# A token mixer's projection in six sections instead of four, its convolution's transfers on another queue, its attention slots dealt by product time

## The chip, the cores and the metric

The kernel runs on one core of a Trainium2 chip. The metric is the time of one execution on the device, in microseconds. The engines are named as the profile names them: PE (TensorE, with PEld for its weight loads), DVE (VectorE), ACT (ScalarE), POOL (GpSimd), and SP (SyncE), which here does nothing but issue transfers and wait. A `q` behind an engine's name (SPq, ACTq, POOLq) is the part of it that issues instructions.

## The reference

One step of a streaming encoder with 2048 new frames and 64 frames of a running stream, 1024 features, one layer. All is float32.

```python
x = layer_norm(x, ln_in_g, ln_in_b)
gq, gk, gv, gr, glow, sq, sk, sv, cb, cc, ch = split_cols(x @ w_in)
# group A: gated linear attention, 4 heads, blocked by 64 frames
lg = log_sigmoid(glow @ w_gate_up + b_gate) / 16
S, go = gla_seq(S0, gq / 8, gk, gv, lg)        # state S carried from chunk to chunk
go = go * rsqrt(mean(go * go) + eps) * gla_norm_g * silu(gr)
# group B: stick-breaking attention on sq, sk, sv
# group C: short gated convolution
co = cb * causal_conv3(cc * ch)                # 256 channels, two columns of state carried
x = LN(alpha * x + concat(go, so, co) @ w_out)
x = LN(alpha * x + relu(x @ w_up)**2 @ w_down)
```

## The kernel before, in words

There are two stages with a barrier between them. `phase_head` does the input norm, the projection `x @ w_in`, the gated linear attention and the convolution; `phase_tail` does the stick-breaking attention, the output product and the feed-forward part. Only `phase_head` is touched by the change.

**The projection.** Frames are cut into four groups g = 0 to 3 of 512, 512, 512 and 576 frames. For one group x lies transposed in SBUF (`xh`, `xl`: a high and a low part, so that three fast products make one float32 product, L111 to L113). An "F" step makes 128 columns of the projection for all frames of the group, features on partitions, and stores them to `zt_dram`; a group has 17 of them, in the order: low-rank gate, attention's k, q and r (F0 to F8), the convolution's three inputs (F9 to F14), stick-breaking's q (F15, F16). A "T" step makes 256 columns for one tile of 128 frames, frames on partitions; a group has four kinds, p = 0 and 1 (attention's v, to `gv_dram`), p = 2 and 3 (stick-breaking's k and v). A group's order is T0, T1, F0 to F16, T2, T3. A "turn" step transposes one tile of x by eight PE transposes (L848) and splits it on ACT (L530) and DVE (L671). F and T steps take weights from a ring of four, which SP loads (L446, L449), ACT copies (L537) and DVE subtracts (L676), in the order of the steps.

**The gated linear attention ("GLA").** It goes by nine groups of frames (eight of 256, and the 64 of the stream). What a group can do before the state reaches it is its "ahead" part: loads from `zt_dram` (L465 to L470), gates (L889), and eight level products (L903, L910), each of which waits for the DVE copy of the one before it (L756, L762). Then come its two tiles, the "body": load of v (L477), `k_turn` (L920), `kv` (L936), `intra` and `inter` (L947, L963), `state` (DVE L775), `sums` (L974), and the gated result, which SP stores (L483).

**The convolution.** Eighteen pieces (nine groups of frames by two halves of the channels) share one buffer `cin`. SP loads three inputs (`c_load`, L492), POOL computes (L813 to L829), SP waits for POOL and stores (L501), and only when that store has landed are the next three loads issued. The last two pieces also load two columns of state (L496), and four pieces store two columns (L505).

**What sets the order.** A planner writes one list of steps, `order`, and every engine walks this same list and does its share of each step, waiting on semaphores. The planner walks the projection's steps (`dense`) and hands out GLA slots in between: one slot (a piece of a body and a piece of an ahead part together) behind each F step and behind every second T step; convolutions from two steps behind F14 on, one a step. What is left when the projection's list has ended is put behind it:

```python
        drained = True
        while True:
            took = take_slot()
            if conv_put < len(conv):
                order += [("c_load", conv_put), ("conv", conv_put)]
                conv_put += 1
            elif not took:
                break
```

A weight load that stands behind a convolution in the list is issued by SP only after SP's wait for that convolution.

## Time and profile before

| | us |
|---|---|
| median of 3 runs | 3136.07 |
| the runs | 3127.56 to 3136.89 |
| the profiled execution: time | 3133.53 |
| the profiled execution: span from its first to its last instruction | 3131.8 |
| PE busy | 2756.6 (88% of the span) |
| DVE busy | 1501.9 (48%) |
| ACT busy | 1065.7 (34%) |
| POOL busy | 266.5 (9%) |
| granted clock of TensorE, mean | 0.931 |

Times in the rows are microseconds from the span's start. A row of a timeline gives the start, the duration, engine, line, operation, destination and sources, and in brackets how long the engine had been idle and what released it. `phase_head` takes the first 977 us, `phase_tail` the rest.

### The profile page before, as it was taken

Reading aid. Unit: us, or ns where it says so; the run is one execution under the profiler, and the core shown is the slowest. Engines: PE = TensorE matmul, PEld = TensorE weight load, DVE = VectorE, ACT = ScalarE, POOL = GpSimd, SP = SyncE. Lnnn points to the kernel's source line nnn. Section 1 sums busy time; section 2 is a strip of 40 time slices with the busy share of each in tenths; the row PEclk is TensorE's granted clock in tenths of the full one; section 3 lists DMA queues with packets and bytes.
Section 4 is the critical chain, followed back from the end, with each engine's and each line's share of the span. In section 5 each row is a group of like instructions: output and inputs, shape, how many; then the busy total and the mean of one; then the engine's idle time right before and its main releaser. Section 6 shows DMA issues by size and latency. Waiting matters only on the chain. (4 is left out here: it accounts for less than half of the span.)

```text
span 3131.8 us, 40707 instructions
## 1 busy us (share of the span) xinstructions
PE 2756.6 (88%) x14670; PEld 2328.9 (74%) x14670; DVE 1501.9 (48%) x2346; ACT 1065.7 (34%) x1768; POOL 266.5 (9%) x285
## 2 busy tenths in 40 slices
PE   5989989899733367999999999999999988999997
PEld 4778787799722355888877888877888866888885
DVE  3446545643433546666556644445644424522224
ACT  1334333333212433444442434443434322322221
POOL 0030020200300001000001100001100000000000
PEclk9989999999855578999999999999999999999998
DMA  4635454343314754666665766665766554545452
GB/s 135 192 117 168 142 165 147 119 126 118 94 30 133 223 165 136 200 214 211 193 209 165 242 193 224 195 206 187 231 206 216 178 174 143 181 157 161 151 172 98
DMA packets 430004, 525.84 MB, mean 168 GB/s; under 512 B 31312, under 2 KB 305152, under 8 KB 429808
## 3 DMA queue, kind: packets, MB, share of 16 engines
q1 hardware_dynamic: 408592, 497.14, 50.2%
q10 hardware_dynamic: 21216, 26.10, 2.4%
q8 instruction: 122, 2.00, 0.3%
q14 instruction: 74, 0.61, 0.1%
HBM read 422.34 MB, written 100.80 MB: 167 GB/s over the span
## 5 line engine op out<-in xcount | busy, mean ns | idle before, releaser
L111 PE MATMUL p_ps_u<-p_xh,p_wh 128*128 128x512 f32 (+1 forms) x1280 | 453.4, 354 | 5.3 <-DVE p_xl L1614 5.3
L112 PE MATMUL p_ps_u<-p_xh,p_wl 128*128 128x512 f32 (+1 forms) x1280 | 451.9, 353 | 0.0
L113 PE MATMUL p_ps_u<-p_xl,p_wh 128*128 128x512 f32 (+1 forms) x1280 | 451.8, 353 | 0.0
L1563 DVE SCALAR_TENSOR_TENSOR p_res<-p_res,p_ps_d 128x512 f32<-128x512 f32 (+1 forms) x340 | 232.1, 685 | 451.4 <-PE p_ps_d L113 445.6
L111 PE MATMUL p_ps_d<-p_wh,p_hh 128*128 128x512 f32 (+1 forms) x1088 | 432.3, 397 | 15.4 <-DVE p_res L1563 13.2
L112 PE MATMUL p_ps_d<-p_wh,p_hl 128*128 128x512 f32 (+1 forms) x1088 | 428.5, 394 | 0.0
L113 PE MATMUL p_ps_d<-p_wl,p_hh 128*128 128x512 f32 (+1 forms) x1088 | 428.2, 394 | 0.0
L1472 ACT ACTIVATE p_wh<-p_wst 128x1024 fp32r<-128x1024 f32 x288 | 294.0, 1049 | 278.8 <-PE p_ps_d L113 219.6
L1621 DVE TENSOR_TENSOR p_r<-p_r 128x512 f32<-128x512 f32 (+1 forms) x160 | 95.8, 599 | 461.4 <-ACT p_hh L1502 461.2
L676 DVE TENSOR_TENSOR p_wl<-p_wst,p_wh 128x1024 fp32r<-128x1024 f32 x96 | 118.0, 1236 | 356.1 <-ACT p_wh L537 355.8
L1495 ACT ACTIVATE p_r<-p_ps_u 128x512 f32<-128x512 f32 (+1 forms) x160 | 83.8, 524 | 578.9 <-PE p_ps_u L113 578.9
L111 PEld LDWEIGHTS p_ps_u<-p_xh,p_wh 128*128 128x128 f32 x1280 | 241.7, 189 | 35.6 <-DVE p_xl L1614 6.2
L113 PEld LDWEIGHTS p_ps_u<-p_xl,p_wh 128*128 128x128 f32 x1280 | 241.4, 189 | 31.2
L112 PEld LDWEIGHTS p_ps_u<-p_xh,p_wl 128*128 128x128 f32 x1280 | 241.5, 189 | 28.5
L111 PEld LDWEIGHTS p_ps_d<-p_wh,p_hh 128*128 128x128 f32 (+1 forms) x1088 | 203.5, 187 | 65.5 <-DVE p_res L1563 18.0
L113 PEld LDWEIGHTS p_ps_d<-p_wl,p_hh 128*128 128x128 f32 (+1 forms) x1088 | 203.1, 187 | 48.0
L112 PEld LDWEIGHTS p_ps_d<-p_wh,p_hl 128*128 128x128 f32 (+1 forms) x1088 | 203.6, 187 | 43.8
L111 PE MATMUL p_ps_m<-p_xh,p_wh 128*128 128x512 f32 (+1 forms) x640 | 234.0, 366 | 0.0
L112 PE MATMUL p_ps_m<-p_xh,p_wl 128*128 128x512 f32 (+1 forms) x640 | 228.6, 357 | 0.0
L113 PE MATMUL p_ps_m<-p_xl,p_wh 128*128 128x512 f32 (+1 forms) x640 | 228.4, 357 | 0.0
L1703 POOL TENSOR_TENSOR p_aw<-p_sg,p_keep 128x512 f32<-128x512 f32 (+2 forms) x84 | 89.9, 1070 | 1367.6 <-DVE p_keep L1659 1367.6
L111 PE MATMUL p_ps_m<-p_wh,p_xh 128*128 128x256 f32 (+1 forms) x544 | 165.1, 303 | 41.4 <-DVE p_xl L671 18.8
(154 smaller groups left out, 4748.5 us busy)
## 6 DMA issues: line engine op xcount, KB each, us to landing
p_wl<-wlo_scratch SPq DMA_DIRECT2D x216, 512.0 KB, 5.2
p_wst<-in_w_up SPq DMA_DIRECT2D x128, 512.0 KB, 5.8
p_wst<-in_w_down SPq DMA_DIRECT2D x128, 512.0 KB, 5.0
p_wst<-in_w_in SPq DMA_DIRECT2D x96, 512.0 KB, 3.9
wlo_scratch<-p_wl SPq DMA_DIRECT2D x72, 512.0 KB, 3.5
p_kk<-ks_scratch SPq DMA_DIRECT2D x84, 256.0 KB, 5.8
p_vv<-vs_scratch SPq DMA_DIRECT2D x84, 256.0 KB, 4.5
p_wst<-in_w_out SPq DMA_DIRECT2D x32, 512.0 KB, 5.9
```

The source lines that it names most:

```text
L111: pe.matmul(out, lhs_hi, rhs_hi, start=first, stop=False, skip_group_check=skip)
L112: pe.matmul(out, lhs_lo, rhs_hi, start=False, stop=False, skip_group_check=skip)
L113: return pe.matmul(out, lhs_hi, rhs_lo, start=False, stop=last, skip_group_check=skip)
L676: dve.tensor_tensor(wl[:, u % WRING, :], wst[:, u % WSTG, :], wh[:, u % WRING, :].bitcast(F32), ALU.subtract).then_inc(wlo_done, 1)
L1472: act.activation(wh[:, u % WRING, :], wst[:, u % WSTG, :], ACT.Copy).then_inc(whi_done, 1)
L1495: act.activation(r[:, i % 2, :cc], ps_u[:, i % 2, :cc], ACT.Relu).then_inc(relu_done, 1)
L1563: dve.scalar_tensor_tensor(out=acc, in0=acc, scalar=scale, in1=ps_d[:c, d % DB, :], op0=ALU.mult, op1=ALU.add).then_inc(d_free, 1)
L1621: dve.tensor_tensor(r[:, i % 2, :cc], r[:, i % 2, :cc], r[:, i % 2, :cc], ALU.mult).then_inc(sq_done, 1)
L1703: pool.tensor_tensor(aw[:m, u % AW, i, :w], sg[:m, n % SIG, :w], keep[:m, n % KEEP, 513 - w:513], ALU.mult).then_inc(a_pool, 1)
```

## The change

**Sections.** `dense` is now written from a list of six sections instead of four groups. Groups 0 and 1 are as before. Then come for groups 2 and 3 only attention's parts (T0, F0 to F8, T1), and after these for groups 2 and 3 the rest (F9 to F16 between T2 and T3). The weights are loaded and split as often as before (96 units). The tiles of groups 2 and 3 are visited twice: in the second visit x is loaded from `xn_dram`, where its normed form was stored in the first, and transposed and split again. That makes 26 turns instead of 17. T1 now stands at the end of its section, and the loads of v wait for its stores. The norms of the next section's tiles are dealt every two F steps instead of every three.

**Slots.** An F step counts 2 and a T step 1, from F8 of group 0 on; slots are handed out so that their number keeps in step with that sum, up to two behind one step.

**Convolution.** Its loads and stores are issued by POOL, in the same order and with the same waits, in the step `conv`; SP has none of them any more. A piece may start right behind F14 of its group.

```diff
@@ -210,40 +210,59 @@
...
+        BOTH, GLA_PART, REST = ([0, 1], list(range(len(fs))), [2, 3]), ([0], list(range(gla_f + 1)), [1]), ([2], list(range(gla_f + 1, len(fs))), [3])
+        sections = [(0, BOTH), (1, BOTH), (2, GLA_PART), (3, GLA_PART), (2, REST), (3, REST)]
+        visits = []
+        for sec, (g, _) in enumerate(sections):
+            again = g in [x for x, _ in sections[:sec]]
+            visits += [dict(sec=sec, t=t, o=o, c=c, again=again) for t, o, c in gtiles[g]]
+        visit_no = {(vt["sec"], vt["t"]): i for i, vt in enumerate(visits)}
+        NORMS = len([vt for vt in visits if not vt["again"]])
...
+        for sec, (g, (first, middle, final)) in enumerate(sections):
+            more = tiles_of(sec + 1) if sec + 1 < len(sections) else []
+            opening = [t_steps(sec, g, p) for p in first]
...
             else:
-                dense += one + two
+                for steps in opening:
+                    dense += steps
+            dense += [("x_load", i) for i in more]
+            for n, f in enumerate(middle):
+                dense.append(("F", sec, g, f, None if fs[f][1] == RANK else weights("F", fs[f][0])))
+                for x, i in enumerate(more):
+                    if not visits[i]["again"]:
+                        if n == min(2 * x, len(middle) - 2):
+                            dense.append(("norm_a", i))
+                        elif n == min(2 * x + 1, len(middle) - 1):
+                            dense.append(("norm_b", i))
+            for p in final:
+                for ti, step in enumerate(t_steps(sec, g, p)):
+                    dense.append(step)
+                    if p == final[-1] and 1 <= ti <= len(more):
+                        dense.append(("turn", more[ti - 1]))
+            dense += [("turn", i) for i in more[len(gtiles[g]) - 1:]]
 
...
@@ -295,32 +314,30 @@
...
+            nonlocal ahead_at, body_at
+            found, a, b = [], ahead_at, body_at
+            if b < NG and a > b and ("T", source(b), 1) in done:
+                found += bodies[b].pop(0)
+                if not bodies[b]:
+                    body_at += 1
+            if a < NG and a <= body_at + 1 and ("F", source(a), gla_f) in done:
+                found += aheads[a].pop(0)
+                if not aheads[a]:
+                    ahead_at += 1
             order.extend(found)
             return bool(found)
...
@@ -330,6 +347,11 @@
                     order.append(("w_load", next_w + WSTG))
                 next_w += 1
 
+
+        n_slots = sum(len(x) for x in aheads) + 2 * len(bodies[-1]) + NG
+        opens = dense.index([x for x in dense if x[:4] == ("F", 0, 0, gla_f)][0]) + 1
+        weight = [{"F": 2, "T": 1}.get(x[0], 0) if i > opens else 0 for i, x in enumerate(dense)]
+        spent = taken = 0
...
@@ -339,65 +361,56 @@
...
+            spent += weight[i]
             if step[0] in ("F", "T"):
                 split_weights(i)
-                dense_at[step[:3] if step[0] == "F" else step[:4]] = len(dense_at)
-                if step[0] == "F" or step[3] % 2 == 1:
-                    take_slot()
-                ready = [dense_at.get(("F", min(t // 512, 3), conv_f), len(dense_at)) for x, t, cnt in conv]
-                if conv_put < len(conv) and ready[conv_put] + 2 <= len(dense_at):
-                    order += [("c_load", conv_put), ("conv", conv_put)]
+                for n in range(2):
+                    if taken + n < n_slots * spent / sum(weight) and (n == 0 or taken + 1.5 < n_slots * spent / sum(weight)):
+                        taken += take_slot()
+                done.add(("F",) + step[2:4] if step[0] == "F" else ("T",) + step[2:4] if step[4] == len(gtiles[step[2]]) - 1 else None)
+                if conv_put < len(conv) and ("F", min(conv[conv_put][1] // 512, 3), conv_f) in done:
+                    order.append(("conv", conv_put))
                     conv_put += 1
-        drained = True
-        while True:
-            took = take_slot()
+        while take_slot() or conv_put < len(conv):
             if conv_put < len(conv):
-                order += [("c_load", conv_put), ("conv", conv_put)]
+                order.append(("conv", conv_put))
                 conv_put += 1
-            elif not took:
-                break
-        assert next_w == len(wunits) and body == NG
+        assert next_w == len(wunits) and body_at == NG
 
 
...
@@ -417,12 +430,17 @@
         def _(sp):
             for what, *at in order:
                 if what == "x_load":
-                    t = at[0]
-                    if t >= XS:
-                        sp.wait_ge(x_hi, 2 * (t - XS + 1))
-                        sp.wait_ge(x_lo, 2 * (t - XS + 1))
-                        sp.wait_ge(xn_out[t % XS], 16 * (t // XS))
-                    sp.dma_start(xs[:TILES[t][1], t % XS, :], x_tile(t)).then_inc(x_in[t % XS], 16)
+                    i = at[0]
+                    vt, sl = visits[i], i % XS
+                    if i >= XS:
+                        sp.wait_ge(x_hi, 2 * (i - XS + 1))
+                        sp.wait_ge(x_lo, 2 * (i - XS + 1))
+                        sp.wait_ge(xn_out[sl], 16 * len(range(sl, min(i, NORMS), XS)))
+                    t0 = TILES[vt["t"]][0]
+                    if vt["again"]:
+                        sp.wait_ge(xn_out[vt["t"] % XS], 16 * (vt["t"] // XS + 1))
+                    src = xn_dram[t0:t0 + vt["c"], :] if vt["again"] else x_tile(vt["t"])
+                    sp.dma_start(xs[:vt["c"], sl, :], src).then_inc(x_in[sl], 16)
                 elif what == "rows":
                     load_row_broadcast(sp, g_b[:], a["ln_in_g"], rows_in)
                     load_row_broadcast(sp, b_b[:], a["ln_in_b"], rows_in)
...
@@ -472,6 +490,7 @@
                     j = at[0]
                     g, i, m, cs = tiles[j]
                     t = GG[g][0] + i * P
+                    wait_stores(sp, results[("T", source(g), 1)])
                     if j >= VS:
                         wait_tile(sp, j - VS)
                     sp.dma_start(v[:m, j % VS, :], gv_dram[t:t + m, :]).then_inc(v_in[j % VS], 16)
@@ -481,34 +500,10 @@
...
-                elif what == "c_load":
-                    k = at[0]
-                    x, t, cnt = conv[k]
-                    if x == 0:
-                        wait_stores(sp, results_of(min(t // 512, 3), conv_f))
-                    if k:
-                        sp.wait_ge(c_out, 16 * k)
-                    for n, z in enumerate((Z_CC, Z_CH, Z_CB)):
...
@@ -805,6 +797,16 @@
                     k = at[0]
                     x, t, cnt = conv[k]
                     u, y, tmp = cu[:, x, :], cin[:, 1, :cnt], cin[:, 0, :cnt]
+                    if x == 0:
+                        wait_stores(pool, results[("F", min(t // 512, 3), conv_f)])
+                    if k:
+                        pool.wait_ge(c_out, 16 * k)
+                    for n, z in enumerate((Z_CC, Z_CH, Z_CB)):
+                        pool.dma_start(cin[:, n, :cnt], zt_dram[z + P * x:z + P * x + P, t:t + cnt]).then_inc(c_in, 16)
+                    if t == SEQ:
+                        pool.wait_ge(cs_out, 16 * (x + 1))
+                        with nc.allow_non_contiguous_dma(reason="two columns of state"):
+                            pool.dma_start(u[:, 0:2], a["state_conv"][0, 0][:, P * x:P * x + P].rearrange("w p -> p w")).then_inc(c_prev, 16)
                     if k == 0:
                         pool.wait_ge(consts_in, CONSTS)
                     if t == SEQ:
@@ -827,6 +829,14 @@
                     pool.tensor_tensor(y, y, tmp, ALU.add).then_inc(c_y, 1)
                     pool.wait_ge(c_y, 6 * k + 5)
                     pool.tensor_tensor(y, y, cin[:, 2, :cnt], ALU.mult).then_inc(c_y, 1)
+                    pool.wait_ge(c_y, 6 * k + 6)
+                    pool.dma_start(mixt_dram[768 + P * x:768 + P * x + P, t:t + cnt], y).then_inc(c_out, 16)
+                    if t + cnt in (SEQ, T):
+                        dst = a["conv_state_p" if t + cnt == SEQ else "conv_state_s"][0, 0]
+                        with nc.allow_non_contiguous_dma(reason="two columns of state"):
+                            pool.dma_start(dst[:, P * x:P * x + P].rearrange("w p -> p w"), u[:, cnt:cnt + 2]).then_inc(cs_out, 16)
+            pool.wait_ge(cs_out, 64)
+            pool.wait_ge(c_out, 16 * len(conv))
```

PE, in the list of `phase_head`, from the projection's last products to the stage's end, before (`p_ps_m` is the projection's PSUM tile, `p_ps_l`, `p_ps_k`, `p_ps_s`, `p_ps_o` and `p_ps_g` are GLA's):

```order
L113 MATMUL p_ps_m<-p_wl,p_xh 64x256
L910 MATMUL p_ps_l<-p_gq,p_gk 128x128 x4
L920 MATMUL p_ps_k<-p_ident,p_ksf 128x128 x2
L889 MATMUL p_ps_g<-p_glow,p_wgu 128x256 x2
L936 MATMUL p_ps_s<-p_v,p_kt 64x128 x8
L947 MATMUL p_ps_o<-p_att,p_v 128x128 x4
L963 MATMUL p_ps_o<-p_qs,p_st 128x2x64 x2
L920 MATMUL p_ps_k<-p_ident,p_ksf 128x128 x2
L963 MATMUL p_ps_o<-p_qs,p_st 128x2x64 x2
L974 MATMUL p_ps_g<-p_sq,p_ones 128x512
```

The row of `p_ps_l` is group 6's last level product, group 7 follows; the list goes on like this through the stream's group, 48 GLA steps in all behind the last `p_ps_m` product. PE at the same place, now, down to the branch that ends the stage:

```order
L111 MATMUL p_ps_m<-p_wh,p_xh 64x256
L112 MATMUL p_ps_m<-p_wh,p_xl 64x256
L113 MATMUL p_ps_m<-p_wl,p_xh 64x256
L922 MATMUL p_ps_l<-p_gq,p_gk 64x64 x2
L932 MATMUL p_ps_k<-p_ident,p_ksf 64x128 x2
L948 MATMUL p_ps_s<-p_v,p_kt 64x128 x4
L959 MATMUL p_ps_o<-p_att,p_v 128x64 x4
L975 MATMUL p_ps_o<-p_qs,p_st 128x128 x2
L986 MATMUL p_ps_g<-p_sq,p_ones 128x256
```

Six GLA steps are left behind the last product; 42 have moved ahead of it.

SP's queue at the end of the convolutions, before (`p_cin` and `p_cu` are the convolution's buffers, `p_on` GLA's result, `p_v` GLA's v):

```order
L505 DMA out_conv_state_p<-p_cu 128x2x1
L492 DMA p_cin<-zt_scratch 128x64 x3
L496 DMA p_cu<-in_state_conv 128x2x1
L501 DMA mixt_scratch<-p_cin 128x64
L505 DMA out_conv_state_s<-p_cu 128x2x1
L483 DMA mixt_scratch<-p_on 128x4x128
L492 DMA p_cin<-zt_scratch 128x64 x3
L496 DMA p_cu<-in_state_conv 128x2x1
L501 DMA mixt_scratch<-p_cin 128x64
L505 DMA out_conv_state_s<-p_cu 128x2x1
L477 DMA p_v<-gv_scratch 128x512 x2
```

The load of `p_v` on the last row stands behind the last convolution's stores. SP's last rows of the stage, now:

```order
L467 DMA p_wst<-in_w_in 128x4x256 x2
L502 DMA mixt_scratch<-p_on 128x4x128 x2
L496 DMA p_v<-gv_scratch 64x512
L502 DMA mixt_scratch<-p_on 128x4x64
L504 DMA out_gla_state_p<-p_st 128x2x128
L505 DMA out_gla_state_s<-p_st 128x2x128
```

SP has no row of the convolution left. POOL, the last piece of the convolution, now (before, POOL had only the seven arithmetic rows here):

```order
L805 DMA p_cin<-zt_scratch 128x64 x3
L809 DMA p_cu<-in_state_conv 128x2x1
L820 TENSOR_TENSOR p_cu<-p_cin 128x64
L822 TENSOR_SCALAR p_cin<-p_cu,p_cw 128x64
L823 TENSOR_SCALAR p_cin<-p_cu,p_cw 128x64
L825 TENSOR_TENSOR p_cin<-p_cin 128x64
L827 TENSOR_SCALAR p_cin<-p_cu,p_cw 128x64
L829 TENSOR_TENSOR p_cin<-p_cin 128x64
L831 TENSOR_TENSOR p_cin<-p_cin 128x64
L833 DMA mixt_scratch<-p_cin 128x64
L837 DMA out_conv_state_s<-p_cu 128x2x1
```

POOL issues the three input loads, the state's load, the result's store and the state's store itself, and has nothing else behind them in this stage.

## Rows read from the trace of the kernel before

**Rows 1.** the page, part 2, 40 slices of 78.3 us: busy tenths of PE.
```profile
PE   5989989899733367999999999999999988999997
```

**Rows 2.** the stretch behind the projections: us, busy of PE, PEld, DVE, ACT, POOL, clock, DMA.
```profile
838.00:972.00 134.00, 55.73 (x280) 41.36 (x280) 46.85 (x138) 25.89 (x53) 11.56 (x21) 0.61 0.18 35
```

**Rows 3.** PE's timeline after its last projection product: start, us, [idle before <- releaser].
```profile
837.92 1.16 PE L910 MATMUL p_ps_l<-p_gq,p_gk 64*128 64x128 f32 x8
...
899.48 2.30 PE L936 MATMUL p_ps_s<-p_v,p_kt 64*64 64x128 f32 x16 [48.90 <-DMA p_v<-gv_scratch]
...
925.50 1.41 PE L903 MATMUL p_ps_l<-p_qb,p_ex 128*128 128x128 f32 x8 [1.81 <-DVE p_att L756]
```

**Rows 4.** SP's queue of transfers, same stretch: start, us, line, destination<-source.
```profile
888.77 0.43 SPq L505 DMA_DIRECT2D out_conv_state_s<-p_cu  x1
889.25 0.93 SPq L477 DMA_DIRECT2D p_v<-gv_scratch  x2
...
977.04 0.36 SPq L1348 DMA_DIRECT2D p_ident<-in_ident  x1
```

**Rows 5.** POOL's timeline, the last six convolutions, first instruction of each, and two other rows.
```profile
804.52 0.74 POOL L818 TENSOR_TENSOR p_cu<-p_cin 128x256 f32<-128x256 f32 x1 [167.17 <-DMA p_cin<-zt_scratch]
805.36 0.93 POOL L820 TENSOR_SCALAR p_cin<-p_cu,p_cw 128x256 f32<-128x256 f32 x1
...
816.30 0.74 POOL L818 TENSOR_TENSOR p_cu<-p_cin 128x256 f32<-128x256 f32 x1 [4.77 <-DMA p_cin<-zt_scratch]
...
828.75 0.74 POOL L818 TENSOR_TENSOR p_cu<-p_cin 128x256 f32<-128x256 f32 x1 [5.43 <-DMA p_cin<-zt_scratch]
...
851.15 0.72 POOL L818 TENSOR_TENSOR p_cu<-p_cin 128x256 f32<-128x256 f32 x1 [16.13 <-DMA p_cin<-zt_scratch]
...
870.12 0.32 POOL L818 TENSOR_TENSOR p_cu<-p_cin 128x64 f32<-128x64 f32 x1 [12.10 <-DMA p_cu<-in_state_conv]
...
885.37 0.32 POOL L818 TENSOR_TENSOR p_cu<-p_cin 128x64 f32<-128x64 f32 x1 [12.23 <-DMA p_cu<-in_state_conv]
```

**Rows 6.** SP's queue at a projection's end, 192 to 211 us.
```profile
205.63 0.43 SPq L449 DMA_DIRECT2D p_wst<-in_w_in  x1
```

**Rows 7.** waits from 0 to 840 us: us in total, times, longest.
```profile
PE p_ps_m L111 <- issue: 16.9, 4, 7.0
...
PE p_ps_m L111 <- ACT p_outb L546: 5.7, 2, 3.9
```

**Rows 8.** PE's groups by shape, 0 to 838 us: count | busy us, mean ns.
```profile
L903 PE MATMUL p_ps_l<-p_qb,p_ex 128*128 128x128 f32 x336 | 46.4, 282 | 10.2 <-DVE p_qb L738 7.5 <-DVE p_att L756 2.6
...
L920 PE MATMUL p_ps_k<-p_ident,p_ksf 128*128 128x128 f32 x24 | 4.6, 272 | 0.0
```

**Rows 9.** PE's timeline: a block of 12 transposes of a tile of x.
```profile
626.73 1.65 PE L848 MATMUL p_ps_m<-p_ident,p_xs 128*128 128x128 f32 x12 [0.54 <-DVE p_xl L671]
```

**Rows 10.** PE's timeline, 530 to 540 us: a product that waits for a load.
```profile
533.62 2.25 PE L936 MATMUL p_ps_s<-p_v,p_kt 64*64 64x128 f32 x16 [2.44 <-DMA p_v<-gv_scratch]
```

**Rows 11.** PE's timeline: neighbouring projection products of both kinds.
```profile
759.98 0.29 PE L112 MATMUL p_ps_m<-p_xh,p_wl 128*128 128x288 f32 x1
760.11 0.30 PE L113 MATMUL p_ps_m<-p_xl,p_wh 128*128 128x288 f32 x1
...
836.80 0.28 PE L111 MATMUL p_ps_m<-p_wh,p_xh 128*64 128x256 f32 x1
836.92 0.28 PE L112 MATMUL p_ps_m<-p_wh,p_xl 128*64 128x256 f32 x1
```

**Rows 12.** transfers of 0 to 990 us: count, KB each, median us from issue to landing.
```profile
p_cin<-zt_scratch SPq DMA_DIRECT2D x48, 128.0 KB, 3.2
zt_scratch<-p_outb ACTq DMA_DIRECT2D x32, 144.0 KB, 1.7
...
out_conv_state_s<-p_cu SPq DMA_DIRECT2D x2, 1.0 KB, 8.5
```

**Rows 13.** POOL's timeline at the first convolution of the run.
```profile
184.63 2.04 POOL L820 TENSOR_SCALAR p_cin<-p_cu,p_cw 128x256 f32<-128x256 f32 x1
```

More of the change, by code:

```diff
@@ L211, in weights, with t_steps @@
             return len(wunits) - 1
[L213 removed]
+        def t_steps(sec, g, p):
             u = weights("T", pairs[p], 0)
             weights("T", pairs[p], 1)
[L216 to L246 removed]
@@ new lines, in t_steps @@
+            return [("T", sec, g, p, ti, u) for ti in range(len(gtiles[g]))]
+        BOTH, GLA_PART, REST = ([0, 1], list(range(len(fs))), [2, 3]), ([0], list(range(gla_f + 1)), [1]), ([2], list(range(gla_f + 1, len(fs))), [3])
[4 more added lines that the diff above has]
+            visits += [dict(sec=sec, t=t, o=o, c=c, again=again) for t, o, c in gtiles[g]]
@@ L320, in phase_head @@
             if step[0] == "T":
-                unit_end[step[4]] = unit_end[step[4] + 1] = i
-            elif step[0] == "F" and step[3] is not None:
-                unit_end[step[3]] = i
+                unit_end[step[5]] = unit_end[step[5] + 1] = i
+            elif step[0] == "F" and step[4] is not None:
+                unit_end[step[4]] = i
         def split_weights(i):
@@ L385, in phase_head @@
                     freed.append((x_lo, n_turn))
[L386 removed]
+                turned_by[visits[step[1]]["sec"]] = n_turn
             elif step[0] == "gate":
@@ L396, in wait_stores @@
                     eng.wait_ge(out_st[q], 16 * len(range(q, upto, OUTS)))
-        def results_of(g, f):
-            step = [x for x in order if x[:3] == ("F", g, f)][0]
-            return out_no[step] + len(moving(GROUPS[g][1]))
         def wait_tile(eng, j):
@@ new lines, in _ @@
+                    for n, (o, cnt) in enumerate(moving(GROUPS[g][1]) if what == "F" else [(gtiles[g][at[3]][1], 256)]):
+                        q = (i + n) % OUTS
+                        act.wait_ge(m_mm, m + n + 1)
+                        if i + n >= OUTS:
+                            act.wait_ge(out_st[q], 16 * ((i + n) // OUTS))
+                        act.activation(outb[:rows, q, :cnt], ps_m[:rows, (m + n) % DB, :cnt], ACT.Copy).then_inc(m_out, 1)
+                        act.wait_ge(m_out, i + n + 1)
+                        t = GROUPS[g][0] + o
```

167 lines of the change are left out of this document (55 added, 112 removed).

## The prediction

> **What bounds the kernel now.** I read the page's 40 slices first: PE is busy nearly everywhere but in slices 11 to 15, some 390 us in which it is busy three to seven tenths [rows 1]. The second view, the busy time of the stretch behind the projection, shows how little is done there: in 134 us PE is busy 55.7, DVE 46.9, ACT 25.9, POOL 11.6, and the granted clock is 0.61, more time at 1.2 than at 2.4 GHz [rows 2]. The third, PE's timeline, shows what that work is: the last projection product ends at 837.9, then come only GLA steps, 48 of them, with one wait of 48.9 us for a load of v, and short waits of 1.8 us for DVE [rows 3]. SP's queue says why v was late: it went out at 889.25, directly behind the store of the last convolution at 888.77; the next stage's first transfer goes out at 977.04 [rows 4]. So from 837.9 to 977.0, 139 us, the end of the first stage is a chain of GLA and convolution with nothing beside it. POOL's timeline gives the pace of the convolution: the last six pieces begin at 804.52, 816.30, 828.75, 851.15, 870.12 and 885.37, and POOL mostly waits for their loads [rows 5]. The second stage has no instruction changed; I take its 2154.8 us (3131.8 - 977.0) as they are, cold start of PE included, since PE is nearly idle ahead of it in both versions.
>
> **The projection's end, E.** It moves by five things.
> 1. Weight loads no longer stand behind the convolution. At 205.63 a weight load went out only after POOL's piece was stored [rows 6], and PE stood still; the waits of this kind sum to 16.9 us (PE on its queue) and 5.7 us (PE on ACT, which was itself waiting for weights) [rows 7]. All 22.6 us go. What is late next is DVE's split of the same weights, which is up to four units ahead.
> 2. 42 of the 48 GLA steps now lie between products. GLA's eight kinds of PE groups were busy 133.3 us for 134 steps up to 838 us (first and last of the eight in [rows 8]), so 1.0 us a step; eight of the 42 are the stream's of half the size, 0.5 us. 34 x 1.0 + 8 x 0.5 = +38 us. PE pays that in full; the DVE and ACT work of these steps (about 47 and 26 us) hides under it, since DVE is at half load.
> 3. Nine more turns of eight transposes. Twelve take 1.65 us [rows 9], so 1.1 us each: +9.9. Their ACT and DVE halves (about 1 us each) and nine loads of 512 KB lie beside products.
> 4. Slots stand closer. At seven places two level products now follow each other with no projection product between, and PE waits for DVE's copy, 1.8 us at worst [rows 3]: +12.6. At about four more places than before a load of v or of gates is used one T step (2.9 us) later, not two; such a wait is 2.4 us [rows 10]: +9.8.
> 5. Less lies behind the norms, since they are dealt sooner; the trace shows no wait of PE that I could price, so nothing.
>
> E = 837.9 - 22.6 + 38.0 + 9.9 + 22.4 = 885.6 us.
>
> **GLA no longer ends the stage.** Six stream steps are left at 1.0 us [rows 8], a wait for v of 2.4 [rows 10], about 2 us of ACT and DVE between them, the result's store and the states' at 1.7 us each [rows 12], 1 us for the barrier: 15 us. By GLA alone the next stage would start at 900.6.
>
> **The convolution's six last pieces now end it.** They need F14 of group 3 (the last input's last half), which in the new list is followed by only two F steps, five T steps and 13 GLA steps. Products of 288 columns start 0.13 us apart, those of 256 columns 0.12 [rows 11]: 2 x 48 x 0.133 = 12.8, 5 x 24 x 0.12 = 14.4, GLA 6 x 1.0 + 7 x 0.5 + 1.8 = 11.3. So F14 ends 38.5 us ahead of E, at 847.1. From there the chain goes, at SP's prices:
> - ACT's copy and issue 1.0, store 1.7, loads 3.2 [rows 12]: 5.9;
> - piece to piece 11.8, 12.5, then 22.4, 19.0, 15.3 [rows 5]. The 22.4 had SP's loads of gates ahead of the piece; I take 15, above 12.5 because 256 elements of four bytes are stored before it;
> - the last piece's arithmetic 3.4 and its state's store 8.5 [rows 5, 12].
>
> Sum 5.9 + 11.8 + 12.5 + 15 + 19.0 + 15.3 + 3.4 + 8.5 = 91.4. With 1 us for the barrier the next stage starts at 847.1 + 91.4 + 1 = 939.5 at SP's prices, 37.5 us sooner than before.
>
> **What a transfer issued by POOL costs.** The trace has none. On this chain there are 30: 18 loads of inputs, 6 stores, 2 loads and 4 stores of state. Below: SP's price or even less, if its queue is shorter for having no other work; I put the lower end at +0, as the chain already has SP's waits without its traffic. Above: +2.04 us each, the longest POOL instruction on such a tile [rows 13]. I take +0.74, what POOL needs for one pass over the tile and the row it is nearest to in kind [rows 5]: 30 x 0.74 = 22.2. So the next stage starts at 961.7, and 15.3 us are gained: 3133.5 - 15.3 = 3118.2. The profiled execution (3133.53, span 3131.8) lies 2.5 us below the median of the runs, 3136.07, and within them; I leave it there and say 3118.
>
> The rows show 0.36 to 0.43 us for an issue by SP and 3.2 us to the landing of an input [rows 4, 6, 12]. The Trainium skill, DMA: Bandwidth & Descriptors, "Latency and other measured facts", says that the first byte comes after about 1 us for a transfer of GpSimd's software path and 0.6 us for the hardware path. By that page the premium would be an estimated 0.4 us each and the time about 3108. Its table "Issuing engine by pattern" speaks against the change: simple loads and stores belong to Sync.
>
> **The rivals.**
> - *The GpSimd queue costs no more than SP's.* Then 3133.5 - 37.5 = 3096. For it: most of each piece's period is landing time, not issue. Against: POOL must end its arithmetic before it can issue, and issue before it can compute. 30%.
> - *The convolution is hidden and GLA ends the stage*, at 900.6: 3133.5 - 76.4 = 3057. It needs six pieces in about 50 us; the shortest period in the trace is 11.8 us, six are 71. 5%.
> - *Slower: the convolution's chain on POOL.* Place: the six last pieces, behind the projection's end. It decides from 37.5 / 30 = 1.25 us a transfer on. POOL's first scaling pass took 2.04 us where the same instruction takes 0.93 elsewhere [rows 5, 13], so something can double its work; at 2.04 us each the stage ends at 939.5 + 61.2 = 1000.7, 23.7 us later than before: 3157. For it: DVE is busier beside these pieces now than before. Against: most of POOL's rows are short. 18%. The Trainium skill, SBUF — State Buffer, "SBUF: two separate sides", has such a rule: a GpSimd transfer cannot write its descriptors while DVE runs a two-port operation. No row here can show it, since POOL issued nothing.
> - *The projection is stretched by as much as the chain gives.* If the dense slots cost 15 us more than item 4 says, E is 900.6 and the time 3133. For it: PE had to wait 48.9 us once for a load, and SP still waits for GLA's result (L483) ahead of weight loads. Against: with a slot behind nearly each F step PE waited only 10.2 us for all 42 level products' operands [rows 8]. 7%.
>
> **How the numbers follow.** The forecast, a premium between 0.4 and 1.1 us, has 40%: 3108 to 3130, and stands for 3118. The low end of the range: no premium and no loss by closer slots, 3096 - 22.4 = 3074, so 3075. The high end: 3150, short of the slow rival's 3157, which leaves out a tenth of the chances on either side. No change means within 0.3% of before, 9.4 us, about what this kernel's runs can tell apart. Faster: three quarters of the forecast's 40, the 30 and the 5, so 65% less 4 for an unpriced loss: 0.61. Same: the rest of the forecast, half of the stretched case and part of the slow one, 0.22. Slower: 0.17.
>
> **What the profile after would show.** Right: PE's last projection product near 886 us; no PE wait of 3 us or more for weights at 200, 410, 600 us; PE idle from about 900 to 960 with POOL alternating between loads and arithmetic every 15 us; the next stage's first transfer near 962. The premium shows as the time between a piece's last pass and the first pass of the next: 4.8 and 5.4 us before [rows 5], near 8 by my forecast, as before by the first rival, over 10 by the slow one. Wrong: PE's last product beyond 900 (item 4 too small); a stage that ends with GLA's last product; or a second stage that is not 2155 us long, which no step of mine touches.

## The result, and the profile after

The changed kernel takes 3226.26 us (median of 4 runs, 3220.1 to 3230.9) against 3134.91 for the kernel before on the same chip: a ratio of 1.0295, 95% interval 1.0269 to 1.0320. It is 3% slower; the forecast was 3118 with a range that ended at 3150. Its profiled execution has a span of 3218.3 us and a mean granted clock of 0.926, against 3131.8 and 0.931.

On the page, part 2, with the granted clock in tenths beside PE (slices of 80.5 us here), the hole of [rows 1] has moved to slices 13 to 15 (4, 1, 4 tenths), and slices 3 to 10, at 8 or 9 before, stand at 7 to 9:

```profile
PE   5979788789894147999998999999999988999997
...
PEclk9989899889897558999998999999999999999998
```

SP's queue says by how much the first stage is longer. The next stage's first transfer went out at 977.04 before [rows 4]:

```profile
1065.56 0.35 SPq L1360 DMA_DIRECT2D p_ident<-in_ident  x1
```

That is 88.5 us later. The second stage takes 3218.3 - 1065.6 = 2152.7 us, against 2154.8. So the whole loss lies ahead of 1065.6.

PE's timeline, the answer to [rows 3], splits it: the last projection product begins at 999.62 (the same row of before stands at 837.48), and after the six attention steps that are left PE stands still for 68.6 us, from 1005.3 on, until the next stage has its first data.

```profile
999.62 0.28 PE L111 MATMUL p_ps_m<-p_wh,p_xh 128*64 128x256 f32 x1
...
1073.85 1.08 PE L1782 MATMUL p_ps_a<-p_ident,p_res 128*128 128x128 f32 x4 [68.59 <-DMA p_res<-out_new_sb_k_p]
```

The projection's end is 162 us later where 47.7 were forecast. Behind it things went much as forecast. POOL's timeline, the answer to [rows 5], shows the last six pieces as the chain that ends the stage: the first load, the first pass of each piece, the last state store and the end of the wait for it.

```profile
961.77 1.60 POOL L805 DMA_DIRECT2D p_cin<-zt_scratch  x3 [80.36 <-DMA zt_scratch<-p_outb]
...
966.45 0.73 POOL L820 TENSOR_TENSOR p_cu<-p_cin 128x256 f32<-128x256 f32 x1 [2.88 <-DMA p_cin<-zt_scratch]
...
980.03 0.72 POOL L820 TENSOR_TENSOR p_cu<-p_cin 128x256 f32<-128x256 f32 x1 [1.94 <-DMA p_cin<-zt_scratch]
...
994.98 0.73 POOL L820 TENSOR_TENSOR p_cu<-p_cin 128x256 f32<-128x256 f32 x1 [4.10 <-DMA p_cin<-zt_scratch]
...
1014.16 0.72 POOL L820 TENSOR_TENSOR p_cu<-p_cin 128x256 f32<-128x256 f32 x1 [8.65 <-DMA p_cin<-zt_scratch]
...
1032.93 0.31 POOL L820 TENSOR_TENSOR p_cu<-p_cin 128x64 f32<-128x64 f32 x1 [7.50 <-DMA p_cu<-in_state_conv]
...
1045.93 0.31 POOL L820 TENSOR_TENSOR p_cu<-p_cin 128x64 f32<-128x64 f32 x1 [5.30 <-DMA p_cu<-in_state_conv]
...
1049.84 0.72 POOL L837 DMA_DIRECT2D out_conv_state_s<-p_cu  x1
1065.54 0.10 POOL L1697 MEMSET p_power<- 128x1 f32 x1 [14.98 <-POOLq L77]
```

So the question is the projection. Here is what PE waited for up to 1000 us (us in total, times, longest), the answer to [rows 7]. The waits for weights are gone, and a crowd of others has come: in [rows 8] the level products (L903 before, L915 now) waited 10.2 us in all, now 40.8.

```profile
PE p_ps_s L948 <- DMA p_v<-gv_scratch: 29.6, 7, 7.6
PE p_ps_l L915 <- DVE p_att L748: 25.3, 9, 5.9
...
PE p_ps_g L901 <- DMA p_gk<-zt_scratch: 17.3, 3, 8.4
PE p_ps_l L915 <- DVE p_qb L730: 15.5, 3, 9.0
PE p_ps_m L860 <- DVE p_xl L663: 15.2, 8, 6.6
PE p_ps_o L975 <- DVE p_st L767: 9.8, 4, 2.7
```

One such wait, followed through three engines (start, us, line, [idle before <- releaser]). PE ends an F product at 382.4 and then stands before a level product for DVE's p_qb:

```profile
381.99 0.39 PE L113 MATMUL p_ps_m<-p_xl,p_wh 128*128 128x512 f32 x1
391.35 2.05 PE L915 MATMUL p_ps_l<-p_qb,p_ex 128*128 128x128 f32 x8 [8.98 <-DVE p_qb L730]
393.05 0.77 PE L111 MATMUL p_ps_m<-p_xh,p_wh 128*128 128x512 f32 x1
```

DVE makes p_qb (L730) behind the split of the next weights (L668), for whose input it waited 5.8 us:

```profile
388.87 1.23 DVE L668 TENSOR_TENSOR p_wl<-p_wst,p_wh 128x1024 fp32r<-128x1024 f32 x1 [5.81 <-ACT p_wh L529]
390.01 0.42 DVE L726 TENSOR_TENSOR p_ex<-p_ex,p_gk 128x256 f32<-128x256 f32 x1
390.35 0.86 DVE L730 TENSOR_TENSOR p_qb<-p_ex,p_gq 64x256 f32<-64x256 f32 x2
```

And ACT copies those weights (L529) behind the silu's three passes (L587 to L591, attention's work too) and behind its copy of the product just made (L539):

```profile
385.78 1.06 ACT L591 ACTIVATE p_gg<-p_gg 128x1024 f32<-128x1024 f32 x1
386.74 0.58 ACT L539 ACTIVATE p_outb<-p_ps_m 128x512 f32<-128x512 f32 x1
387.35 0.33 ACTq L550 DMA_DIRECT2D zt_scratch<-p_outb  x1
387.78 1.06 ACT L529 ACTIVATE p_wh<-p_wst 128x1024 fp32r<-128x1024 f32 x1 [0.46 <-ACT p_outb L539]
```

Nothing here is slow: DVE is busy 437 of 920 us. Each engine walks one shared list in its order, and in that list the slot stands behind "copy and split the next weights". What PE wants first stands behind what it wants a product later. The row at 393.05 shows the second half of the price: a matmul of 512 columns takes 0.77 us where it took 0.39. The granted clock was 1.00 from 378.0 to 382.4 and 0.50 from 391.35 to 394.0: PE comes back from its stop at the lower of its two clock levels, 1.2 instead of 2.4 GHz.

The same happens in SP's queue. There two weight loads hold the queue from 522.36 for 7.1 us, since the second needs the staging buffer that DVE frees with its split at 527.86; only then do the loads of v go out, and PE, which was ready at about 525.9, begins with them at 533.53 after 7.62 us of waiting for p_v:

```profile
522.36 7.13 SPq L464 DMA_DIRECT2D p_wst<-in_w_in  x2
529.67 0.96 SPq L496 DMA_DIRECT2D p_v<-gv_scratch  x2
```

### The profile page after: what moved, and what is told of

The parts are those of the page before. It is cut to its first block and busy times, and to the rows that moved or that the text cites. A ratio compares the mean times of both kernels' runs of the same rounds, so it can differ in the third digit from the quotient of the medians.

```text
span 3218.3 us, 40958 instructions
## 1 busy us (share of the span) xinstructions
PE 2778.5 (86%) x14742; PEld 2350.6 (73%) x14742; DVE 1518.9 (47%) x2364; ACT 1076.5 (33%) x1786; POOL 312.4 (10%) x363
## 5 line engine op out<-in xcount | busy, mean ns | idle before, releaser
L668 DVE TENSOR_TENSOR p_wl<-p_wst,p_wh 128x1024 fp32r<-128x1024 f32 x96 | 117.4, 1236 | 387.9 <-ACT p_wh L529 387.9
L539 ACT ACTIVATE p_outb<-p_ps_m 128x256 f32<-128x256 f32 (+3 forms) x153 | 70.1, 458 | 418.7 <-PE p_ps_m L113 417.3
```

The costliest lines, as they stand in the source:

```text
L539: act.activation(outb[:rows, q, :cnt], ps_m[:rows, (m + n) % DB, :cnt], ACT.Copy).then_inc(m_out, 1)
L668: dve.tensor_tensor(wl[:, u % WRING, :], wst[:, u % WSTG, :], wh[:, u % WRING, :].bitcast(F32), ALU.subtract).then_inc(wlo_done, 1)
```

## The experiments

My theory after this reading: the new slot rule costs the time, because of where the slot stands in the list. The rivals: the sections, GpSimd's queue, or the mere amount of work moved ahead of the projection's end. The change has three parts, and these are the edits that undo them.

Undo S, the sections (the two norm rules go back with it):
```
-        sections = [(0, BOTH), (1, BOTH), (2, GLA_PART), (3, GLA_PART), (2, REST), (3, REST)]
+        sections = [(0, BOTH), (1, BOTH), (2, BOTH), (3, BOTH)]
-                        if n == min(2 * x, len(middle) - 2):
+                        if n == 3 * x + 1:
```
Undo N, the slots by product time (a group's first slot again two products behind its inputs):
```
-                for n in range(2):
-                    if taken + n < n_slots * spent / sum(weight) and (...):
-                        taken += take_slot()
+                if step[0] == "F" or step[4] % 2 == 1:
+                    take_slot()
```
Undo C, the convolution's transfers by GpSimd:
```
-                    order.append(("conv", conv_put))
+                    order += [("c_load", conv_put), ("conv", conv_put)]
...
+                elif what == "c_load":          # in SyncE's program, as before
```
With undo C a piece also waits again until two steps behind F14.

Each group of runs had the kernel before beside it on the same chip, and there it took 3134.9 to 3141.7 us. Every ratio below is against that one; a difference of two medians from different groups can be off by some 7 us for the chip alone, and by the ratios some of them come out up to 10 us apart.

**The convolution's edit alone** (undo S and N).

> The kernel before with one part of the change alone: the convolution's loads and stores are issued by POOL; four sections and the old slot rule stay. Theory A (the closer slots cost the time) and theory B (the sections cost it) both expect a gain: the weights' waits of 22.6 us go, and the load of v in the last stretch no longer stands behind the convolution (48.9 us of PE's wait). GLA's 48 steps then take some 90 us behind the last product and the convolution's chain ends beside them: the next stage starts near 977 - 22 - 45 = 910 us, the time is about 3068 us. Theory C (POOL as an issuer costs the time, in its own queue or by holding DVE up) expects 3150 us or more.

Measured: 3047.09 us (3045.41 to 3048.36), ratio 0.9702 [0.9686, 0.9718]: 94 us faster, more than any theory gave it. **The slot rule alone** (undo S and C):

> The kernel before with the new slot rule alone (slots by product time, up to two behind one step); four sections, the convolution on SP. 25 of the 48 GLA steps move ahead of the last product, and ten times two level products follow each other. Theory A: PE's waits for DVE's p_qb and p_att grow from 10 us to 40 or more, the last product moves from 838 to 900 or later, and the time does not fall: 3140 to 3180 us. Theory B and C: the steps that move are hidden at 1 us each, the last stretch gets 40 us shorter, 3110 us.

Measured: 3290.61 us, ratio 1.0474 [1.0458, 1.0489]. The sign is theory A's, the size is far beyond it: 150 us in place of 39 at most (3180 against the 3141 of before on that chip). PE waits 92.2 us for v there (six times, 39.8 at the longest), and level products 74.8 us for p_att and p_qb. **The sections alone** (undo N and C):

> The kernel before with six sections alone (groups 2 and 3 visited twice); the old slot rule, the convolution on SP. The old rule leaves 48 GLA steps behind the last product here too. Theory A: only the nine turns and a little waiting are added, 3145 to 3160 us. Theory B: most of the 90 us stands here, 3190 us or more, with PE waiting for v (its load stands behind the stores of T1) and for turns.

Measured: 3164.09 us, ratio 1.0073 [1.0058, 1.0088], a little above A's range. **The change without the sections** (undo S):

> The changed kernel with its sections undone (four again); new slot rule and POOL's convolution stay. 23 GLA steps are left behind the last product. Theory A: the last product comes at 880 to 920 us and the stage ends 30 to 60 us behind it, about 3110 to 3150 us; about as slow as the slots make it. Theory B: all of the loss is gone and the gain of the other parts shows, under 3080 us.

Measured: 3217.47 us, ratio 1.0241 [1.0225, 1.0256]. Both numbers missed: without the sections the changed kernel is as slow. **The change without the slot rule** (undo N):

> The changed kernel with the old rule for attention slots (one behind every F product and behind every second T product). Theory A (dealing the slots by product time is what costs, and the other two edits act as they did alone): sections +23 and GpSimd's convolution -94 against the kernel before, so 3070 us (3055 to 3085), and 48 attention steps stay behind the last product. Rival B (the sections cost more once they stand with GpSimd's transfers, since the second turn of two groups and the convolution's loads then compete): 3100 or more.

Measured: 3054.05 us, ratio 0.9716 [0.9701, 0.9730]. Theory A within its range, B is out. **The change without GpSimd's transfers** (undo C):

> The changed kernel with the convolution's loads and stores issued by SyncE again (sections and new slots kept). If the convolution's transfers are worth by GpSimd what they were worth alone (94 us), this takes 3226 + 94 = 3320 us (3290 to 3340). If what they give shrinks where TensorE waits for ScalarE and VectorE anyway: 3240 to 3280. It tells whether the three parts add up: 3141 + 23 (sections) + 150 (slots) = 3314.

Measured: 3277.44 us, ratio 1.0458 [1.0442, 1.0473], 51 us above the changed kernel, in the range of the second guess: the gain of that part is half of its 94 when PE is held elsewhere, and the three parts don't add up to 3314. With the kernel before and the changed one these six fill the table of three parts: the slot rule adds 113 to 172 us in every setting, GpSimd's transfers take off 51 to 110, the sections move the time between -13 and +23. By the ratios to before on the same chip the three ranges are 121 to 182, 51 to 112 and -5 to +23.

The windows up to the projection's end say what these parts do to PE (stretch; its length; busy of PE, PEld, DVE, ACT, POOL; clock; DMA share; GB/s). Before, then the convolution alone, then the change without the slot rule, then the changed kernel:

```profile
80.00:837.90 757.90, 705.84 (x4452) 621.91 (x4451) 376.10 (x651) 268.73 (x419) 106.89 (x134) 0.95 0.45 141
```
```profile
80.00:801.30 721.30, 692.90 (x4440) 609.34 (x4438) 379.60 (x650) 267.54 (x417) 148.16 (x195) 0.97 0.47 149
```
```profile
80.00:811.30 731.30, 700.77 (x4520) 617.71 (x4519) 388.95 (x669) 277.74 (x436) 140.53 (x185) 0.98 0.48 154
```
```profile
80.00:999.70 919.70, 777.41 (x4763) 679.05 (x4762) 437.35 (x802) 302.24 (x484) 140.52 (x191) 0.91 0.39 124
```

Between the last two PE's idle time grows from 30.5 to 142.3 us, and its busy time from 700.8 to 777.4: 112 us of waiting, and 77 of work, of which the 42 moved steps should be 38; the rest goes with the clock, 0.98 against 0.91.

Now the place in the list. **Slots ahead of the weights**: the changed kernel, with the slots ahead of the copy and split of the next weights.

```
                 if step[0] in ("F", "T"):
-                split_weights(i)
                 for n in range(2):
                     ... taken += take_slot()
+                split_weights(i)
```

> The changed kernel with one difference: behind a product the attention slots stand ahead of the next weights' copy (ScalarE) and split (VectorE) in the list, no longer behind them; TensorE's own order is the same. Theory A (the level product waits because its VectorE passes stand behind the weight copy and split of that product): the waits for p_qb and p_att, 41 us in the changed kernel, fall to half or less and the time to 3140 to 3190. Rival B (what holds them is ScalarE's evacuation of the product itself, or the sheer work): 3215 to 3235. Rival C (the weights now come late and PE waits for them instead): 3240 or more, with waits for p_wl.

Measured: 3105.94 us (3104.16 to 3108.88), ratio 0.9881 [0.9867, 0.9896]. Moving one line takes off 120 us and turns the change from 3% slower into 1.2% faster, below theory A's range. PE runs the same instructions in the same order. What it waited for, and its window:

```profile
PE p_ps_m L860 <- DVE p_xl L663: 23.4, 8, 6.5
...
PE p_ps_l L915 <- DVE p_att L748: 7.5, 7, 4.1
PE p_ps_g L901 <- DMA p_gk<-zt_scratch: 7.4, 1, 7.4
PE p_ps_l L915 <- DVE p_qb L730: 7.4, 1, 7.4
...
PE p_ps_s L948 <- DMA p_v<-gv_scratch: 1.4, 1, 1.4
```
```profile
80.00:877.90 797.90, 741.58 (x4765) 650.95 (x4763) 438.04 (x802) 300.23 (x484) 134.33 (x186) 0.96 0.45 143
```

The waits for p_att and p_qb fall from 40.8 to 14.9 us, those for v from 29.6 to 1.4: SP too now meets the loads of v ahead of the weight load that waits for DVE. The longest PE wait shown above, at 391.35, is hardly touched: it is 7.4 us here against 9.0, since the silu's passes and the weights of the product before still stand ahead of its p_qb:

```profile
347.73 2.04 PE L915 MATMUL p_ps_l<-p_qb,p_ex 128*128 128x128 f32 x8 [7.38 <-DVE p_qb L730]
```

The gain comes from the others of its kind. The same instructions that waited 3.8, 3.4 and 2.7 us for p_qb or p_att at 164.1, 195.4 and 623.7 do not wait now, and the one at 412.0 waits 0.9 in place of 5.2. The turns' waits (L860), in contrast, grew from 15.2 to 23.4. The edit moves the ACT, DVE and SP work together, so it does not say how much each queue gives.

No wait for p_wl came in place of the old ones, so rival C is out, and the 42 steps still lie ahead of the projection's end, so the amount of work was not it.

**Which slots are dear with the weights ahead of them.** Never two behind one product:

```
-                for n in range(2):
-                    if taken + n < n_slots * spent / sum(weight) and (...):
-                        taken += take_slot()
+                if taken < n_slots * spent / sum(weight):
+                    taken += take_slot()
```

> The changed kernel, but never two slots behind one product: at most one slot behind each F or T, by product time. Attention steps behind the last product 16 (6 in the changed kernel, 48 before), no neighbouring level products (7). Theory A1 (the second slots behind an F are what PE waits for): most of the 150 us go, 3080 to 3130, and PE's waits for p_qb and p_att fall below 15 us. Rival A2 (slots behind neighbouring T products, 2.9 us apart, are as dear): 3170 to 3230, with the waits for p_att still above 20 us. Rival B (the mere number of steps that stand ahead of the last product sets it, 32 of 42 still do): 3190 to 3215.

Measured: 3149.14 us (3141.91 to 3151.92), ratio 1.0017 [1.0008, 1.0027]. Between the theories: 77 us go, 95 remain against the 3054 of the old rule, and the level products' waits are 14.9 us for p_qb and 16.4 for p_att: not below 15 together, as A1 had it, and not above 20 for p_att, as A2 had it. Second slots behind an F, but a T served only at every second tile:

```
+                    if (step[0] == "F" or step[4] % 2 == 1 and n == 0) and (... as before ...):
```

> The changed kernel, but a T product takes a slot only at every second tile, as before, while an F product may take two, by product time. Attention steps behind the last product 8, neighbouring level products 21 (7 in the changed kernel). Theory A1 (second slots are what is dear): 3230 to 3290, with the waits for p_qb and p_att above 60 us. Rival A2 (slots behind neighbouring T products are what is dear): 3100 to 3160. Rival B (the number of steps ahead of the last product): 3215 to 3230, as the changed kernel.

Measured: 3266.98 us, ratio 1.0390 [1.0373, 1.0407], with 61.9 us of the level products' waits for p_att and p_qb, where the changed kernel has 40.8. A1: the second slot behind one product is the dear one, and slots behind neighbouring T products cost something too.

**Versions that keep the projection in one part.** The convolution by GpSimd, the old slot rule, and the slot ahead of the weights:

```
                 if step[0] in ("F", "T"):
-                    split_weights(i)
                     if step[0] == "F" or step[4] % 2 == 1:
                         take_slot()
+                    split_weights(i)
```

> Convolution by GpSimd alone (3047 us) plus one thing: behind a product the attention slot stands ahead of the next weights' copy and split in the list. Old slot rule, projection in one part. Theory A (attention's VectorE passes behind the weight split hold TensorE): the waits of level products for p_att and p_qb (21 us there) fall by half, 3030 to 3042. Rival B (with one slot per two T products the helpers catch up anyway): 3043 to 3051. Rival C (later weights hold TensorE, waits for p_wl of 3 us and more): 3055 or more.

Measured: 3008.16 us (3006.75 to 3009.27), ratio 0.9599 [0.9583, 0.9615]. It is the fastest kernel of the study, 127 us below before and 218 below the change, and below theory A's range. The moved line is worth 39 us here (3047 to 3008): the fault was in the kernel before as well. Its window, beside that of the convolution alone above, has 7.5 us of idle PE in place of 28.4, and a mean granted clock of 1.00:

```profile
80.00:766.60 686.60, 679.12 (x4439) 601.63 (x4437) 382.00 (x650) 266.37 (x418) 145.39 (x195) 1.00 0.50 156
```

The new slot rule on top of it, with second slots:

```
-                    if step[0] == "F" or step[4] % 2 == 1:
-                        take_slot()
+                    for n in range(2): ... as in the changed kernel
```

> Projection in one part, GpSimd's convolution, the new slot rule with its second slots, and the slots ahead of the weights' copy and split: the 3217 us kernel with the one difference that helped the changed kernel by 120 us. Theory A: the same gain or more, since its waits for p_att and p_qb are larger (61 us against 41): 3050 to 3100, last product near 850 (1022 without). Rival B (the gain came with the sections): above 3150.

Measured: 3085.95 us, ratio 0.9846 [0.9829, 0.9863]: 132 us below the same kernel with the weights ahead of the slots (3217), in A's range. The new rule with no second slots:

```
+                    if taken < n_slots * spent / sum(weight):
+                        taken += take_slot()
```

> Projection in one part, GpSimd's convolution, never more than one slot behind a product but by product time (40 steps behind the last product against 48), slots ahead of the weights' copy and split. Theory A (with the slots ahead a slot behind every T costs little more than its own work): 3025 to 3045, below 3047, since the attention tail that ends the stage there is shorter by 8 steps. Rival B (neighbouring T slots still hold TensorE): 3055 to 3100.

Measured: 3043.40 us, ratio 0.9711 [0.9696, 0.9726]. Within A's range, but 35 us above the old rule. So with the list mended the old rule is still the better one: PE still waits for p_qb 25.1 us with second slots and 7.6 without, against 2.8. In the longest of them, with second slots, DVE stood before the split of the weights because ACT copied these behind the silu's three passes (ACT L587 to L591, 544.48 to 547.70), and p_qb came behind that split:

```profile
548.67 1.23 DVE L668 TENSOR_TENSOR p_wl<-p_wst,p_wh 128x1024 fp32r<-128x1024 f32 x1 [4.76 <-ACT p_wh L529]
```

I did not move the silu, so how much of the rest it holds stays open.

## Why the prediction was wrong, step by step

**Step 4, closer slots, failed.** The forecast was +22.4 us; with step 2's 38.0 the change of slots was to move the projection's end by 60.4. The runs with and without it (both with sections and GpSimd's transfers) have their last product at 810.90 and 999.62: +188.7. With the slots ahead of the weights it is 877.56: +66.7, the forecast within 7 us. PE's busy time grows by 40.8 against the 38.0 of step 2, which is right. The idle time grows by 25.8 against the 22.4 of step 4, but that is luck, for it is not what I had priced. The level products wait 5.0 us more, not 12.6; the loads of gates and v 6.3 us less, not 9.8 more; and 21.2 us come from the turns' transposes, which wait for DVE's split of the tile before and had no term in the sum. These are their rows without the new slot rule (2.2) and with it, slots ahead of the weights (23.4):

```profile
PE p_ps_m L865 <- DVE p_xl L668: 2.2, 4, 0.5
```
```profile
PE p_ps_m L860 <- DVE p_xl L663: 23.4, 8, 6.5
```

So the missing 122 us are one thing, the place of the slot in the list, and it has two parts by the windows: 86 us more waiting and 36 us more busy time for the same instructions, at a clock of 0.91 against 0.96. In my working, step 4 took as the price of a closer slot what PE had waited in [rows 3] and [rows 10]. The 1.8 us of [rows 3] come from the tail, where no product's copy, no weight copy and no split lie between two slots. And I took the helpers' queues as empty "since DVE is at half load". I never asked the one that the changed loop calls for: what stands ahead of the slot's ACT, DVE and SP work in their queues, and for what does that wait? The rows of the wait at 391.35 show the chain in three hops, though there the silu holds it too; that the place in the list sets the time is shown by the run with the moved line. The sign that the prediction named for this step, a last product beyond 900, came.

**The rival of a stretched projection** had the right place, at 7% and a price of 15 us, with waits for loads and for SP as its reason and not the weights' copy and split; the excess over steps 2 and 4 was 188.7 - 60.4 = 128. I sized it by what would cancel the gain and gave it no upper bound. One was in the trace of before, among PE's waits up to 838 us, beside the sum of 10.2 us that I used from [rows 8]:

```profile
PE p_ps_l L903 <- DVE p_qb L738: 7.5, 3, 4.7
```

A level product had already waited 4.7 us for a p_qb there, with one slot behind a product; 42 moved steps at that price are 197 us. The measured 128, slower clock included, lie within, and a range with that bound would have reached them.

**Step 1, weights no longer behind the convolution:** forecast -22.6. With GpSimd's transfers alone the last product moves from 837.48 to 800.98, -36.5: PE's idle time falls by 23.7 and its busy time by 12.9, as the clock rises from 0.95 to 0.97. The waits were sized right; that a wait removed also gives back clock was left out.

**Step 3, nine more turns:** forecast +9.9; the two kernels above with the old slot rule and GpSimd's transfers, which differ in the sections alone, have their last product at 800.98 and 810.90, +9.9. Right with the old slot rule. With the new one the turns wait 15.2 us for p_xl up to the last product (1.6 before), so that their ACT and DVE halves no longer "lie beside products".

**Step 5** was priced at nothing, and no run shows a wait that belongs to it.

**GLA no longer ends the stage, the convolution does:** right. In the changed kernel PE's last attention product is over at about 1005, 60 us ahead of the next stage's first transfer. In the fastest kernel, with 48 steps behind the last product, attention ends the stage instead: its last product is over at 845.3, the next stage starts at 851.4.

**The convolution's chain and the price of a GpSimd transfer.** From the first load of the six to the next stage the forecast was 961.7 - 849.8 = 111.9 us, with 22.2 of premium in it. Measured: 1065.56 - 961.77 = 103.8, and 104.3 with the slots ahead:

```profile
845.79 1.60 POOL L805 DMA_DIRECT2D p_cin<-zt_scratch  x3 [64.21 <-DMA zt_scratch<-p_outb]
...
950.12 0.10 POOL L1697 MEMSET p_power<- 128x1 f32 x1 [15.19 <-POOLq L77]
```

That is 14.1 us over the forecast's sum at SP's prices, 0.47 us for each of 30 transfers. It looks like the premium of 0.4 to 1.1 that I forecast, but 6.0 us of it belong to no transfer. The last state store has landed at 1057.7, 7.9 us behind its issue, where I had 8.5. Then POOL executes a DRAIN of 6.44 us (the longer of the two in this row; it starts at 1057.9), and only behind it comes the barrier. With SP issuing the transfers the same instruction took 0.43 us, so that my 1 us for the barrier was short:

```profile
L74 POOLq DRAIN  x2: 431/1029/1627, 888.0 to 3124.2; - x2
```
```profile
L74 POOLq DRAIN  x2: 1627/4034/6442, 1057.9 to 3211.2; - x2
```

It takes 6.4 us in every kernel here whose convolution is issued by POOL, and none whose convolution is issued by SP has it; where attention ends the stage it lies beside attention's work. What is left, 8.1 us, is 0.27 us a transfer. The estimate of 0.4 us from the Trainium skill, DMA: Bandwidth & Descriptors, "Latency and other measured facts", was nearer than my 0.74. The pauses between a piece's last pass and the next piece's first are 6.3 and 8.7 us for the two that were 4.9 and 5.6 before, around the 8 of the forecast. The six first passes, however, take 79.5 us from first to last and took 80.9 before, so the pieces as a row are no slower than they were on SP's crowded queue. The slow rival, 2.04 us a transfer, is out. (Its price was not the longest POOL instruction on such a tile, as the prediction has it: one of 2.84 us stands at 588.11 in the trace of before.) The rival without a premium is out by these two pauses and by the stage's end, but not by the row of pieces.

**The gain of GpSimd's transfers was under-sized.** I saw 22.6 us of weights in it, and for the rest a chain with a premium. Alone it is worth 94 us: 36.5 at the projection's end, and some 51 behind it, where the next stage now starts at 889.0, 88 us after the last product and no longer 139. The 48.9 us that PE waited for v behind the convolution's store [rows 3] are gone with this edit alone (1.9 are left); I had counted them as what moving the GLA steps would give.

**The second stage:** forecast 2154.8 us, measured 2152.7. Right.

The sum: the projection's end came 114.4 us later than forecast (1000.0 against 885.6), the tail behind it was 10.5 us shorter (65.6 against 76.1), the second stage 2.1 us: 3118.2 + 114.4 - 10.5 - 2.1 = 3220, the time of the profiled execution; the median of the runs is 3226.

## What to carry to other kernels

When a change puts work closer behind a product in a list that all engines walk, price the wait by the helper engines' queues: write down what stands ahead of the operand on ACT, DVE and the DMA queue, and for what that in turn waits. A half-empty engine says nothing about it. Put what PE needs next ahead of what it needs a product later; one moved line was worth 120 us here, more than two of the three edits were. And a stop of PE is paid twice, in the wait and in the slower clock behind it, so count removed and added waits with something on top (here 23.7 us of waits went and 12.9 of busy time with them; 86 came and 36 with them).

## What the runs showed of the hardware

- GpSimd issues its software transfers at 0.53 to 0.60 us each (three loads of 128 KB in 1.60 us, a store in 0.60) and tiny ones of 256 x 4 bytes at 0.71 to 0.73, against SP's 0.36 to 0.43 [rows 4, 6]. The landing of an input took 2.5 us in the median of the changed kernel and 3.0 with the convolution's edit alone, against 3.2 on SP's queue [rows 12].
- The state's stores of 1 KB in 4-byte elements land after 8.1 to 10.2 us on GpSimd's queue too (medians of the changed kernel and of the one with the slots ahead), as 8.5 on SP's [rows 12].
- A stage in which GpSimd has issued transfers ends with a DRAIN of 6.44 us on POOL, 0.43 us where SP issued them. It ended the first stage of the changed kernel.
- PE's clock: with 7.5 us of idle in 687 us the granted clock was 1.00, with 28 us in 721 it was 0.97, with 142 in 920 it was 0.91.
